# A product-key retrieval stage: a narrower candidate search, scale products taken elsewhere, and dot products split over GpSimd and ScalarE

**Profiler page.** One profiled execution on the slowest core, in us unless ns is written; L12 is line 12 of the kernel. 1 busy time (PEld: TensorE's weight loads), 2 busy tenths in 40 slices (PEclk: granted clock), 3 DMA queues, 4 the chain that ended last, 5 costly groups with the idle time before them and its releaser, 6 DMA issues. The chain is left out here.

```text
span 2590.4 us, 34342 instructions
## 1 busy us (share of the span) xinstructions
PE 2296.1 (89%) x12048; PEld 1261.7 (49%) x12048; DVE 1893.1 (73%) x4093; ACT 1197.8 (46%) x1670; POOL 339.1 (13%) x267
## 2 busy tenths in 40 slices
PE   6899987984979988989898888999399999999994
PEld 3577664442656733445455454554144444444442
DVE  2455326454664468889989899766499999999996
ACT  2433423234443245554455444655355555555551
POOL 0000000000000000111111111114222222222220
PEclk9799997987989988999999999999699999999997
DMA  9422320003422244666656666679878888887763
GB/s 394 170 67 66 111 82 9 0 0 124 153 85 79 88 170 162 208 207 224 232 189 222 253 226 228 194 270 333 290 272 301 298 302 299 300 300 293 292 227 114
DMA packets 154755, 507.26 MB, mean 196 GB/s; under 512 B 13408, under 2 KB 47232, under 8 KB 145664
## 3 DMA queue, kind: packets, MB, share of 16 engines
q1 hardware_dynamic: 94864, 296.39, 32.2%
q0 software_dynamic: 36864, 134.23, 14.7%
q10 hardware_dynamic: 22896, 75.07, 7.5%
HBM read 422.06 MB, written 83.57 MB: 195 GB/s over the span
## 5 line engine op out<-in xcount | busy, mean ns | idle before, releaser
L230 PE MATMUL u_ps<-h_hi,lin_hi 128*128 128x512 f16 x1024 | 401.2, 392 | 7.5 <-PEq L64 7.5
L209 ACT ACTIVATE lin_hi<-lin_raw,lin_wsc 128x1024 f16<-128x1024 f32 x196 | 224.0, 1144 | 385.8 <-DVE lin_wsc L124 330.0
L230 PE MATMUL u_ps<-h_lo,lin_hi 128*128 128x512 f16 x1024 | 400.0, 391 | 0.0
L230 PE MATMUL u_ps<-h_hi,lin_lo 128*128 128x512 f16 x1024 | 399.1, 390 | 0.0
L2121 PE MATMUL y_ps<-v_hi,a_hi 128*128 128x512 f16 x1024 | 389.2, 380 | 10.4 <-issue 9.5
L2122 PE MATMUL y_ps<-v_lo,a_hi 128*128 128x512 f16 x1024 | 389.1, 380 | 0.0
L2123 PE MATMUL y_ps<-v_hi,a_lo 128*128 128x512 f16 x1024 | 389.1, 380 | 0.0
L1598 POOL DMA_INDIRECT u_row<-u_rows_dram,picked x128 | 149.6, 1169 | 1575.7 <-DVE picked L1811 923.1
L215 DVE SCALAR_TENSOR_TENSOR lin_lo<-lin_raw,lin_wsc,lin_hi 128x1024 f16<-128x1024 f32 x196 | 250.6, 1279 | 143.8 <-ACT lin_hi L209 143.3
L1965 POOL DMA_INDIRECT v_row<-v_dram,picked_v x128 | 182.2, 1423 | 526.1 <-DVE acc L2057 498.4
L174 ACT ACTIVATE lin_junk<-lin_raw 128x1024 bf16<-128x1024 f32 x196 | 204.4, 1043 | 90.4 <-DMA lin_raw<-w_all_dram 89.9
(11 more groups left out here) (345 smaller groups left out, 3843.0 us busy)
## 6 DMA issues: line engine op xcount, KB each, us to landing
lin_raw<-w_all_dram SPq DMA_DIRECT2D x196, 512.0 KB
v_raw<-v_dram SPq DMA_DIRECT2D x32, 2048.0 KB, 7.5
act_scratch<-ga ACTq DMA_DIRECT2D x128, 256.0 KB
wgt_scratch<-stage ACTq DMA_DIRECT2D x8, 4096.0 KB, 14.6
w_raw<-wgt_scratch SPq DMA_DIRECT2D x32, 1024.0 KB
g_act<-act_scratch SPq DMA_DIRECT2D x32, 1024.0 KB
proj<-w_mod_dram SPq DMA_DIRECT2D x16, 1536.0 KB, 12.1
x_t<-x_t_dram SPq DMA_DIRECT2D x2, 2560.0 KB, 10.1
```

The costliest lines, as they stand in the source:

```text
L209: nc.scalar.activation(self.hi[b][:], self.raw[b][:], ACT.Copy, scale=self.wsc[:, b:b + 1]).then_inc(self.sem("head", b), 1)
L230: last = nc.tensor.matmul(self.ps[b % 2][:, half, 0:ts.stop - ts.start], w_[:, kc, :], x_[:, kc, ts], start=(j == 0 and kc == 0), stop=(j ...
```

**Old kernel.**

| what | us |
|---|---|
| median of three runs | 2581.34 (2576.01 to 2582.69) |
| the profiled execution, its own time | 2592.3 |
| its span in the profile | 2590.4 |
| TensorE busy over the span | 2296.1 (89%) |
| VectorE busy | 1893.1 (73%) |
| ScalarE busy | 1197.8 (46%) |
| GpSimd busy | 339.1 (13%) |
| first and last matmul into `u_ps` (the stage of the change) | starts at 915.2, 1830.5 |
| each of the four one-hot operations, two inputs, 64 of each | 0.68 to 0.69 each |
| `lin_lo` split on VectorE, two inputs, 196 in the kernel | 1.28 each |

**Task.**

```python
v1, i1 = lax.top_k(s1, PEER_TOPK)           # 128 scores per head and side, the best 16
v2, i2 = lax.top_k(s2, PEER_TOPK)
cand = (v1[..., :, None] + v2[..., None, :]).reshape(..., 16 * 16)
vals, ci = lax.top_k(cand, PEER_TOPK)       # the best 16 of the 256 sums
e = take(i1, ci // 16) * N_KEYS + take(i2, ci % 16)
g = softmax(vals)
a = gelu(einsum('nd,nhkd->nhk', xb, u_tab[e]))     # 8 heads x 16 picks a token
out = einsum('nhk,nhkd->nd', g * a, v_tab[e])
```

**Patch.** Three things at once. The candidate sums shrink from 16 x 16 to 112: the first four of side one with all sixteen of side two, the other twelve with the first four of side two (a pair at places x and y can be among the best 16 only if (x+1)(y+1) is at most 16); the pick's place is then worked out with a few more small operations. ScalarE's small product of scales, `lin_out_inv`, is taken three columns ahead, beside the weight's head, and no more at the start of the column. And a dot product of the context tokens is no longer one VectorE operation: GpSimd multiplies the gathered row with `h_tok` in place, and ScalarE sums it by a copy that accumulates. GpSimd now issues the gathers two rows ahead of its multiply.

```diff
             val = sb(c5, "val", [P, 16, TOPK])
             idx = sb(c5, "idx", [P, 16, TOPK], U32)
             idx_t = sb(c5, "idx_t", [P, 2, TOPK, PH], F16)
-            cand = sb(c5, "cand", [P, TOPK * TOPK])
-            cand2 = sb(c5, "cand2", [P, TOPK * TOPK])
+            FULL, SHORT = 4, 4
+            NCAND = FULL * TOPK + (TOPK - FULL) * SHORT
+            assert all((x < FULL or y < SHORT) for x in range(TOPK) for y in range(TOPK) if (x + 1) * (y + 1) <= TOPK)
+            cand = sb(c5, "cand", [P, NCAND])
+            cand2 = sb(c5, "cand2", [P, NCAND])
             cval = sb(c5, "cval", [P, PH, TOPK])
             cidx = sb(c5, "cidx", [P, PH, TOPK], U32)
             part = sb(c5, "part", [P, 2, PICKS], U32)
+            partf = sb(c5, "partf", [P, 3, PICKS])
             part_t = sb(c5, "part_t", [P, 2, PICKS], F16)
             eq = sb(c5, "eq", [P, TOPK, PICKS], F16)
             iota_a = sb(c5, "iota_a", [P, TOPK, PICKS], F16)
@@ -1581,7 +1585,7 @@
             ps_h = pb(c5, "ps_h", [P, 2, 512])
             lin.parts = [slice(NCTX, N)]
             lin.ps, lin.total_ps = banks, ps_tot[:, :]
-            ROUTE_OPS = 16 * 5 + PH * 6
+            ROUTE_OPS = 16 * 5 + PH * 7
...
@@ gpsimd @@
+
+                def gather(j):
                     if j >= NG:
                         pool.wait_ge(s("dot"), j - NG + 1)
                     nc.gpsimd.indirect_dma_start(
                         out=row[j % NG][:], out_offset=None, in_=a["u_rows"],
                         in_offset=bass.IndirectOffsetOnAxis(ap=rows0[:, j:j + 1], axis=0)).then_inc(s(f"ld_urow{j % NG}"), 16)
+                for j in range(NG - 2):
+                    gather(j)
+                pool.wait_ge(s("h_tok"), 2)
+                for j in range(PICKS):
+                    if j + NG - 2 < PICKS:
+                        gather(j + NG - 2)
+                    pool.wait_ge(s(f"ld_urow{j % NG}"), 16 * (j // NG) + 16)
+                    nc.gpsimd.tensor_tensor(row[j % NG][:], row[j % NG][:], h_tok[:], ALU.mult).then_inc(s("dot_terms"), 1)
 
             @block.sync
             def _(sp):
@@ -1638,8 +1651,9 @@
             def _(act):
                 def column(q, b, left=2):
 
-                    lin.inverse_act(act, q, b)
                     lin.act_slab(act, q, b, left)
+                    if (to := lin.ahead(q, b, 3, left)):
+                        lin.inverse_act(act, *to)
                     lin.wait_out(act, q, b)
                     act.wait_ge(s(f"act_st{b}"), 16 * (q - Q_U))
                     nc.scalar.activation(ga[b][:], lin.ps[b % 2][:, 0, :], ACT.Gelu_apprx_tanh,
@@ -1648,17 +1662,35 @@
                     act.dma_start(act_d[bass.ds(4 * (q - Q_U) + b, 1)].rearrange("o p m -> p (o m)"), ga[b][:]
                                   ).then_inc(s(f"act_st{b}"), 16)
 
+                summed = 0
+
+                def dot(n):
+
+                    nonlocal summed
+                    for j in range(summed, min(summed + n, PICKS)):
+                        act.wait_ge(s("dot_terms"), j + 1)
+                        if j:
+                            act.wait_ge(s("dot"), j)
+                        nc.scalar.activation(dot_junk[:], row[j % NG][:], ACT.Copy, accum_out=dots[:, j:j + 1]
+                                             ).then_inc(s("dot"), 1)
+                    summed = min(summed + n, PICKS)
+
                 def quad(q):
                     for b in range(4):
                         column(q, b)
                 lin.square(act, Q_U + 1, 0)
+                for b in range(3):
+                    lin.inverse_act(act, Q_U, b)
                 run(act, Q_U, Q_U + LEAD // 8, quad)
                 for half in (0, 1):
                     act.wait_ge(s("h_turned"), 1)
                     nc.scalar.activation(h_tok[:, half * 512:half * 512 + 512], ps_h[:, half, :], ACT.Copy).then_inc(s("h_tok"), 1)
                 act.wait_ge(s("softmax_in"), 1)
                 nc.scalar.activation(pick[:, 2, :], pick[:, 2, :], ACT.Exp).then_inc(s("softmax_exp"), 1)
-                run(act, Q_U + LEAD // 8, Q_U + LEAD // 4, quad)
+                for m in range(LEAD // 2, LEAD):
+                    column(Q_U + m // 4, m % 4)
+                    if m >= LEAD // 2 + 2:
+                        dot(1)
 
                 def evict(t, k):
 
@@ -1686,9 +1718,14 @@
                         column(*at(t, m))
                         if m > PLAIN:
                             evict(t, m - PLAIN - 1)
+                        dot(1)
                     evict(t, NBATCH - 1)
-                run(act, 0, NTD, tile)
-                rolled(act, Q_U + NK // 4, column, Q_U + (NK - TAIL) // 4)
+                for t in range(NTD):
+                    tile(t)
+                for m in range(NK - TAIL, NK):
+                    column(Q_U + m // 4, m % 4, min(2, (NK - 1 - m) // 4))
+                    dot(2)
+                dot(PICKS)
                 act.wait_ge(s("dot"), PICKS)
                 nc.scalar.activation(coef0, dots[:], ACT.Gelu_apprx_tanh, scale=hinv[:, 0:1]).then_inc(s("dots_act"), 1)
 
@@ -1700,21 +1737,6 @@
                 V.tensor_copy(ident_h[:], ident[:]).then_inc(s("ident_h"), 1)
                 V.tensor_copy(iota_a[:], iota_r[:, 0:TOPK].unsqueeze(2).to_broadcast([P, TOPK, PICKS])).then_inc(s("iota"), 1)
                 dve.wait_ge(s("iota"), 2)
-                taken = 0
-
-                def dot(n):
-
-                    nonlocal taken
-                    for j in range(taken, min(taken + n, PICKS)):
-                        dve.wait_ge(s(f"ld_urow{j % NG}"), 16 * (j // NG) + 16)
-                        if j:
-                            dve.wait_ge(s("dot"), j)
-                        else:
-                            dve.wait_ge(s("h_tok"), 2)
-                        V.scalar_tensor_tensor(out=dot_junk[:], in0=row[j % NG][:], scalar=1.0, in1=h_tok[:],
-                                               op0=ALU.mult, op1=ALU.mult, accum_out=dots[:, j:j + 1]).then_inc(s("dot"), 1)
-                    taken = min(taken + n, PICKS)
-
                 def route(t, m, n):
 
                     def counted(ins):
@@ -1744,9 +1766,11 @@
                         return n
                     h = m // 2
                     settle()
-                    counted(V.tensor_tensor(cand[:, :].rearrange("p (a b) -> p a b", a=TOPK),
-                                            val[:, 2 * h, :].unsqueeze(2).to_broadcast([P, TOPK, TOPK]),
-                                            val[:, 2 * h + 1, :].unsqueeze(1).to_broadcast([P, TOPK, TOPK]), ALU.add))
+                    for x, y, c0 in ((slice(0, FULL), TOPK, 0), (slice(FULL, TOPK), SHORT, FULL * TOPK)):
+                        nx = x.stop - x.start
+                        counted(V.tensor_tensor(cand[:, c0:c0 + nx * y].rearrange("p (a b) -> p a b", a=nx),
+                                                val[:, 2 * h, x].unsqueeze(2).to_broadcast([P, nx, y]),
+                                                val[:, 2 * h + 1, 0:y].unsqueeze(1).to_broadcast([P, nx, y]), ALU.add))
                     held()
                     counted(V.max(cval[:, h, 0:8], cand[:]))
                     held()
@@ -1765,15 +1789,25 @@
                                     cval[:, :, 0:1].to_broadcast([P, PH, TOPK]), ALU.subtract
                                     ).then_inc(s("softmax_in"), 1)
 
-                    V.tensor_scalar(part[:, 0, :].rearrange("p (j h) -> p h j", h=PH), cidx[:], 4, None, ALU.logical_shift_right
-                                    ).then_inc(s("part"), 1)
-                    V.tensor_scalar(part[:, 1, :].rearrange("p (j h) -> p h j", h=PH), cidx[:], 15, None, ALU.bitwise_and
-                                    ).then_inc(s("part"), 1)
+                    for g, bits in enumerate((4, 2)):
+                        V.tensor_scalar(part[:, g, :].rearrange("p (j h) -> p h j", h=PH), cidx[:], bits, None,
+                                        ALU.logical_shift_right).then_inc(s("part"), 1)
+                    V.tensor_copy(partf[:, 2, :].rearrange("p (j h) -> p h j", h=PH), cidx[:]).then_inc(s("part"), 1)
                     for g in (0, 1):
                         V.tensor_copy(idx_t[:, g].rearrange("p a h -> p h a"), idx[:, g:16:2, :]).then_inc(s("part"), 1)
-                    dve.wait_ge(s("part"), 4 * t + 4)
-                    V.tensor_copy(part_t[:], part[:]).then_inc(s("partf"), 1)
+                    dve.wait_ge(s("part"), 5 * t + 5)
+                    V.tensor_copy(partf[:, 0:2, :], part[:]).then_inc(s("partf"), 1)
                     dve.wait_ge(s("partf"), t + 1)
+                    V.scalar_tensor_tensor(out=part_t[:, 0, :], in0=partf[:, 1, :], scalar=float(SHORT - FULL * TOPK // SHORT),
+                                           in1=partf[:, 0, :], op0=ALU.add, op1=ALU.max).then_inc(s("place"), 1)
+                    dve.wait_ge(s("place"), 2 * t + 1)
+                    for g, width in enumerate((TOPK, SHORT)):
```

(14 more changed lines are left out.)

**Estimate beforehand.** Bound by turns: VectorE in the first three tiles, TensorE in the last tile and tail. Sum: 2581 - 17 (tiles) - 5 (lead) + 29 (tail) + 4 (end) = 2592 us, 8 times in 10 between 2550 and 2628.

**Effect.** Slower: a run takes 3.0% more time than it did.

| | before | after |
|---|---|---|
| median, us | 2580.36 (2576.01 to 2582.69) | 2656.2 (2653.75 to 2662.69) |
| ratio, with its 95% interval | | 1.030 (1.0276 to 1.0324), slower |
| span of the profiled execution, us | 2590.4 | 2652.8 |
| granted clock of TensorE over the span | 0.938 | 0.926 |

Each kernel ran four times; with its fourth run the median of before is 2580.36 us. The profiled execution of before was some 10 us above its median, so the two traces differ by 62.4 us where the medians differ by 76. Where the 62.4 us lie is read from moments that both traces have: the first matmul into `u_ps`, VectorE's copy into `pick_t` in the fourth column of each tile, the last group of matmuls into `u_ps`, the store of the picks that ends the stage, and the first matmul of the next stage.

What follows compares the result with a forecast made beforehand.

Steps and rivals of the forecast that it cites:

- the searching tiles: First three tiles: dots and search removed, less the multiply's hold-up, leave 5 or 6 us gained a tile, about 17 in three.
- What VectorE is relieved of: Searching tiles: VectorE loses dots worth 26 us a tile and about 7 us a tile of search.
- The price of the multiply: GpSimd's multiply of 1024 elements: one pass 1.24 us, three passes 3.7, estimated at 2.4 us.
- What the multiply holds up: Searching tiles: VectorE's two-input operations stand still during the multiply, 2.4 x 0.6 = 1.4 us a column, 28 a tile.
- a multiply that holds nothing up: Strongest way to the other side: three tiles near 143 us each, 63 us gained, tail's loss 29, 2548 us in all.
- The lead columns: Columns before the first searching tile: some 5 us gained.
- The tail: Tail's 16 columns: two rows a column through GpSimd take 7.1 us against 5.3, losing 29 us.
- The end of the stage: After the tail: the last pair of rows adds about 4 us before the stage can end.
- The early scale products: Taking the inverses earlier frees a wait only where VectorE has slack: nothing gained.

**Why the prediction was wrong.**

**The outcome and its main cause.** The time rose from 2580 to 2656 us, where 2592 was forecast and the range ended at 2628. The main cause: GpSimd's multiply and VectorE's operations with two inputs don't run side by side, and each multiply cost VectorE 2.0 us, more than the 1.30 us of the dot product that it replaced. Putting the dot products alone back on VectorE gave 2551 us, so their new place costs 105 us (2656.2 - 2551.3), and what else was changed brings 32 (against 2583.6 us for the kernel before beside it). Of the 105 us, 40 lie in the tail and the end behind it (with only the tail's 34 dots back on VectorE the kernel took 2616 us), where GpSimd's pace, 3.5 us a row and more, set the time. The other 65 lie in the columns before it, where GpSimd and VectorE take turns. By the terms of the forecast's sum, in the traces: the searching tiles +21 us where -17 was forecast, the lead columns +4 where -5 was, the last tile and the tail +23 where +29 was, the end +15 where +4 was.

**What VectorE is relieved of: right.** The prediction took 26 us of dots and about 7 us of search from a tile (its own terms, 40 scans at 0.13 us, make 5); the kernel with the dots on VectorE and the narrower search was busy 6 us less a tile on VectorE (141.6 against 147.7), and its tiles took 153, 153 and 151 us instead of 160. One reading was off: the prediction took a tile of before for 165 us, the length of the window it looked at; from mark to mark a tile took 160.

**The price of the multiply: right, partly by luck.** It was put at 2.4 us; it took 2.36 alone and 2.43 on average. But the prediction didn't derive it: its own working gave 1.24 us for one pass over the data and 3.7 for three, and 2.4 was picked between them. One pass was too high already, as the memset of 2432 elements took 2.14 us, 0.9 for 1024. The Trainium skill ("GPSIMD Engine Reference", Elementwise — side-by-side cycle accounting) gives 4497 ns for a `tensor_tensor` of 2048 fp32 elements; half of that, 2.25 us, is an estimate near the trace's 2.36.

**What the multiply holds up: the mechanism right, the size wrong, and with it the sign.** The prediction let each multiply hold VectorE up for 1.4 us, its length times 0.6, the share of two-input operations in VectorE's time, as if multiplies fell anywhere. They cost 2.0 us each: VectorE was busy 156.1 us a tile, against 115.6 without dots and without hold-up. So 40 us a tile came back where 28 were forecast; that is more than the 32 that were taken away, and the tiles went from 160 to 166 and 169 us where they were to gain 5 or 6. The multiply doesn't fall anywhere. GpSimd starts it when ScalarE has ended a dot and the next gather is issued, so it moves in step with the column: 28 of the 57 multiplies between 1150 and 1628 us, in the searching tiles, began while VectorE had a split on. In the pair of columns read closely the multiply began while VectorE ended a split, and the first of the four one-hots behind it (2.7 us of two-input work on end) took 2.84 us instead of 0.68; the multiply after it began beside the scans and outlasted them, so that the next split took 2.11 us instead of 1.27. Two runs support that. With the multiply made to wait for the one-hots the tiles took 150 to 152 us and the kernel 2608. With GpSimd writing for 2.14 us instead of reading two tiles, the tiles took 142 us, against the 143 that the prediction gave for a multiply that holds nothing up; that kernel took 2540 us against 2548. (That forecast's own terms make 2547; it gained 63 us in three tiles, where from 160 to 143 us there are only 51, and it left the lead out, which was 18 us shorter in that kernel than in the changed one.) The turns are what the Trainium skill states ("SBUF — State Buffer", Who interferes with whom): a VectorE instruction with two SBUF inputs contends with a GpSimd instruction that reads SBUF, not with one that only writes. The traces agree on both halves, 0.68 us stretched to 1.56 on average beside the reads, and 0.68 beside the writes.

**The lead columns: wrong by the same step.** They were to gain 5 us and lost 4. The same kernel with the dots on VectorE gained 8 there, so the multiply cost about 12 by these two traces; two more kernels with the same lead took 239.2 and 240.6 us where this one took 236.4, which makes it 12 to 16.

**The tail: the mechanism right, the size near.** Two rows a column were put at 7.1 us, 29 us in all. They took 7.8 us in most of the tail, where every second gather was issued beside a split and took 1.78 us instead of 0.98, and 7.0 in its last columns; the prediction had 1.17 for each gather and nothing for the 0.16 us between two operations. The stretch from the last tile's mark to the last matmuls grew by 23. VectorE's longer operations in the last tile cost little: with the tail's dots back on VectorE and the tile's left on GpSimd that stretch was 202.3 us, with all dots on VectorE 199.0.

**The end of the stage: mis-sized.** The prediction charged 4 us for the last pair of rows; from the last matmuls to the store of the picks the time went from 4.4 to 19.4. When the last group of matmuls starts GpSimd has six rows still to multiply, not two: the last column's pair, the two rows left over and a lag of two. They take 17.5 us, 3.5 for each that needs a gather and 2.3 for each that doesn't.

**The early scale products: not settled.** They were said to bring nothing. No run took them away alone. The 32 us gained with the dots on VectorE are those of the search, the scale products and ScalarE's unrolled program together; in the two traces the lead and the three searching tiles, which carry the searches, became 30 us shorter, the last tile and the tail 4. As no search runs in the last tile and the tail, those 4 aren't the search's; the granted clock of the tail was 1.00 there against 0.98 before, so part of them may be the clock's. One thing did change in the traces: before, VectorE waited 33.0 us between 1030 and 1760 us for that product on ScalarE; with the dots on VectorE and the product taken early it waited 20.7 there for TensorE's totals instead.

**What to carry to other kernels.**

Work moved from VectorE to GpSimd need not be gone from VectorE: if the moved operation reads on-chip memory, as this multiply does, charge VectorE the time for which it meets two-input operations, up to its full length, and move it only if it replaces more; here 1.30 us were traded for 2.0 on average. The share of such operations is no measure of that where semaphores start the two in step. Where such a move is made anyway, place it beside single-input work by a semaphore, which was worth 48 us here, though the kernel stayed 24 us behind the one before. And check the new engine's pace, gather and arithmetic added up for one item, against the shortest column it must serve (5.3 us in the tail), not the longer ones (8 in a searching tile).

**What the hardware showed beyond that.**

A tiny operation with one tensor input was held up too, and by both kinds of GpSimd work. VectorE's `TENSOR_SCALAR` on 128 x 2 f32 elements, from SBUF to SBUF, over 1030 to 1760 us: with the dots on VectorE, with GpSimd's multiply, and with GpSimd only writing.

```profile
L123 DVE TENSOR_SCALAR lin_inv<-lin_tmp 128x2 f32<-128x2 f32 x52 | 8.8, 169 | 1.8
```
```profile
L123 DVE TENSOR_SCALAR lin_inv<-lin_tmp 128x2 f32<-128x2 f32 x47 | 22.2, 473 | 1.6
L124 DVE RECIPROCAL lin_wsc<-lin_inv 128x2 f32<-128x2 f32 x47 | 7.8, 166 | 1.6
```
```profile
L123 DVE TENSOR_SCALAR lin_inv<-lin_tmp 128x2 f32<-128x2 f32 x52 | 21.3, 410 | 1.8
L124 DVE RECIPROCAL lin_wsc<-lin_inv 128x2 f32<-128x2 f32 x53 | 8.8, 166 | 1.8
```

It went from 0.17 us to 0.47 and 0.41 on average, as a few of them took 2 us and more, while the reciprocal right behind it kept its 166 ns in all three. The Trainium skill ("SBUF — State Buffer", Who interferes with whom) lists `tensor_scalar` among the operations that can enter a mode with both ports and so contend with GpSimd; the 410 ns beside a memset agree. Beside the multiplies that was some 14 us of VectorE in these 730 us (47 times 0.30).

The issue of a gather on GpSimd meets VectorE the other way round. In the kernel before it left VectorE's two-input operations at 0.68 and 1.27 us, but its own time in the tail doubled when it began beside one of them. GpSimd, then VectorE:

```profile
1800.67 0.94 POOL L1598 DMA_INDIRECT u_row<-u_rows_dram,picked  x1 [2.94 <-DVE dot_junk L1714]
1802.50 1.88 POOL L1598 DMA_INDIRECT u_row<-u_rows_dram,picked  x1 [0.89 <-DVE dot_junk L1714]
```
```profile
1800.99 1.22 DVE L1714 SCALAR_TENSOR_TENSOR dot_junk<-u_row,h_tok 128x1024 bf16<-128x1024 f32 x1 [0.59 <-DMA u_row<-u_rows_dram,picked]
1802.28 1.28 DVE L215 SCALAR_TENSOR_TENSOR lin_lo<-lin_raw,lin_wsc,lin_hi 128x1024 f16<-128x1024 f32 x1
```

That is what made a tail column of the changed kernel 7.8 us instead of 7.0. Beside the one-hots a gather's issue took 0.9 to 1.1 us in the kernel before. Why the split and the dot hold it up and the one-hots don't was not tried.
